# Scan's Gram products: the lower 64 rows only with their own 64 time columns, and the mask in two parts

## The edit

The lower rows' product moves only the columns that count, 64 of each kind, 128 in all, and writes only that quarter of PSUM. The mask is multiplied in two instructions: the upper 64 partitions in full (512 elements in each partition), and the lower 64 partitions for the columns 64..127 alone (256 elements).

```diff
                     for h, r in enumerate(hs):
-                        mm = pe.matmul(o[h][64:P].rearrange("p a (b t) -> p a b t", b=2), src[r, t1:t1 + 64],
-                                       ar[r, :, t1:t1 + 64].unsqueeze(2).broadcast_to([RHD, 2, 2, 64]),
+                        mm = pe.matmul(o[h][64:P, :, 64:P], src[r, t1:t1 + 64], ar[r, :, t1:t1 + 64],
                                        start=True, stop=True)
...
-                    return v.tensor_tensor(gm[:, 2 * h:2 * h + 2, 2 * P * n:2 * P * (n + 1)],
-                                           psum[:, 2 * n + h, :].rearrange("p (c t) -> p c t", c=2),
-                                           mask.unsqueeze(1).broadcast_to([P, 2, 2 * P]), ALU.mult)
+                    dst = gm[:, 2 * h:2 * h + 2, 2 * P * n:2 * P * (n + 1)]
+                    src = psum[:, 2 * n + h, :].rearrange("p (c t) -> p c t", c=2)
+                    v.tensor_tensor(dst[0:64], src[0:64], mask[0:64].unsqueeze(1).broadcast_to([64, 2, 2 * P]),
+                                    ALU.mult)
+                    late = lambda x: x[64:P].rearrange("p c (a t) -> p c a t", a=2)[:, :, :, 64:P]
+                    return v.tensor_tensor(late(dst), late(src), late(mask.unsqueeze(1))
+                                           .broadcast_to([64, 2, 2, 64]), ALU.mult)
```

## What the kernel has to compute

```python
def step(S, inp):
    r_t, w_t, k_t, v_t, a_t, b_t = inp
    sa = jnp.einsum('bhvk,bhk->bhv', S, a_t)
    S = (S * w_t[:, :, None, :] + sa[..., None] * b_t[:, :, None, :]
         + v_t[..., None] * k_t[:, :, None, :])
    return S, jnp.einsum('bhvk,bhk->bhv', S, r_t)
...
_, y = lax.scan(step, jnp.zeros((B, H, N, N), F32), xs)
```

## Where the time went without the edit

| | |
|---|---|
| median of 3 runs | 2859.67 us (2857.73 to 2863.03) |
| the profiled execution, its own time | 2861.01 us |
| its span, first to last instruction | 2859.0 us |
| TensorE busy | 2823.2 us, 99% |
| VectorE busy | 1717.7 us, 60% |
| ScalarE busy | 1226.9 us, 43% |
| mean granted TensorE clock | 0.998 |

### One profiled run, no edit

How to read it: one execution, slowest core, us unless ns; L and a number is a source line. 1 busy time by engine, 2 the same in 40 slices (tenths; PEclk the granted TensorE clock), 3 DMA queues, 4 the chain that set the end, 5 groups by cost and what they waited for, 6 DMA issues and landing times.

```text
span 2859.0 us, 49983 instructions
## 1 busy us (share of the span) xinstructions
PE 2823.2 (99%) x20901; PEld 2494.8 (87%) x20901; DVE 1717.7 (60%) x2507; ACT 1226.9 (43%) x1828; POOL 53.1 (2%) x102
## 2 busy tenths in 40 slices
PE   9999999999999999999999999999999999999999
PEld 8999878888888888899788888999998888888887
DVE  6467747666556544654666665766666666565444
ACT  5355544333333444543543443554453333333443
POOL 1000000000000000000000000000000000000000
PEclk9999999999999999999999999999999999999999
DMA  7566455555555555455434335545555555555554
GB/s 246 191 168 180 148 177 162 191 178 189 190 184 183 191 191 190 155 177 163 119 105 125 105 96 162 133 120 192 182 178 188 188 190 177 191 191 163 190 191 147
DMA packets 370319, 484.97 MB, mean 170 GB/s; under 512 B 12360, under 2 KB 181655, under 8 KB 370151
## 3 DMA queue, kind: packets, MB, share of 16 engines
q1 hardware_dynamic: 362752, 471.49, 52.6%
q0 software_dynamic: 4112, 7.88, 1.0%
q10 hardware_dynamic: 3302, 3.39, 0.4%
HBM read 475.70 MB, written 7.01 MB: 169 GB/s over the span
## 4 chain that ended last, share of the span: by engine, by line
PE 89%; DVE 7%; ACT 2%; issue 1%; DMA 1%; DVEq 0%; SPq 0%; ACTq 0%
PE psum L353 20%; PE psum L355 10%; PE psum L565 6%; PE psum L357 5%; PE psum L359 5%; PE psum L358 5%; PE psum L569 5%; PE psum L567 5%; PE psum L694 4%; PE psum L696 4%; PE psum L695 4%; PE psum L763 3%; PE psum L762 3%; PE psum L764 3%; DVE w_lo L343 3%
## 5 line engine op out<-in xcount | busy, mean ns | idle before, releaser
L343 DVE TENSOR_TENSOR w_lo<-w_raw,w_hi 128x1024 fp32r<-128x1024 f32 x728 | 859.6, 1222 | 817.0 <-ACT w_hi L334 817.0
L334 ACT ACTIVATE w_hi<-w_raw 128x1024 fp32r<-128x1024 f32 x728 | 733.0, 1054 | 1160.0 <-PE psum L355 587.1
L353 PE MATMUL psum<-act,w_hi 128*128 128x512 f32 x2816 | 989.8, 394 | 5.1 <-DVE w_lo L343 2.6
L355 PE MATMUL psum<-act,w_lo 128*128 128x256 f32 x2816 | 790.8, 281 | 0.0
L353 PEld LDWEIGHTS psum<-act,w_hi 128*128 128x128 f32 x2816 | 529.6, 188 | 132.4 <-DVE w_lo L343 12.1
L355 PEld LDWEIGHTS psum<-act,w_lo 128*128 128x128 f32 x2816 | 530.1, 188 | 0.1
L357 PE MATMUL psum<-act,w_hi 128*128 128x256 f32 (+3 forms) x1360 | 387.9, 285 | 3.5 <-DVE w_lo L343 3.5
L565 PE MATMUL psum<-act,w_hi 128*128 128x256 f32 (+1 forms) x1280 | 387.5, 303 | 0.3 <-issue 0.3
L359 PE MATMUL psum<-act,w_lo 128*128 128x256 f32 (+3 forms) x1360 | 387.1, 285 | 0.0
L358 PE MATMUL psum<-act,w_hi 128*128 128x256 f32 (+3 forms) x1360 | 387.0, 285 | 0.0
L569 PE MATMUL psum<-act,w_lo 128*128 128x256 f32 (+1 forms) x1280 | 360.9, 282 | 0.0
(11 more groups left out here) (397 smaller groups left out, 2767.7 us busy)
## 6 DMA issues: line engine op xcount, KB each, us to landing
w_raw<-w_in SPq DMA_DIRECT2D x128, 1024.0 KB, 5.8
w_raw<-w_down SPq DMA_DIRECT2D x88, 1024.0 KB, 5.1
w_raw<-w_gate_up SPq DMA_DIRECT2D x88, 1024.0 KB, 5.1
w_raw<-w_gate SPq DMA_DIRECT2D x44, 1024.0 KB, 5.2
w_raw<-w_up SPq DMA_DIRECT2D x44, 1024.0 KB, 5.2
w_raw<-w_out SPq DMA_DIRECT2D x16, 1024.0 KB, 5.3
w_raw<-w_o SPq DMA_DIRECT2D x16, 1024.0 KB, 5.0
w_raw<-w_branch_a SPq DMA_DIRECT2D x8, 1024.0 KB, 5.1
```

What stands on the lines that cost most here:

```text
L334: nc.scalar.activation(w_hi[:, s % 2, 2 * h:2 * h + 2, 0:wd], w_raw[:, s % RAW, 2 * h:2 * h + 2, 0:wd], ACT.Copy).then_inc(hi_ready, 1)
L343: nc.vector.tensor_tensor(w_lo[:, s % 2, 2 * h:2 * h + 2, 0:wd], w_raw[:, s % RAW, 2 * h:2 * h + 2, 0:wd], w_hi[:, s % 2, 2 * h:2 * h + 2, ...
L353: pe.matmul(dst.rearrange("p (h n) -> p h n", h=2), w1, both_parts, start=first, stop=False, skip_group_check=True)
L355: return pe.matmul(dst[:, 0:n], w0, act_hi[:, k, tok], start=False, stop=last, skip_group_check=True)
```

## Expected

TensorE, busy 2823.2 of 2859.0 us, was taken as the bound. Waits for masks, 4.5 us, less 0.4 us from the shorter product gave 4.1 us on 2859.7: 2863.8 us, range 2859.3 to 2868.0.

## On the chip

Run time stayed within half a per cent, up by 0.17%.

The changed kernel takes 2864.01 us (median of 22 runs) where the kernel before takes 2858.72 (22 runs): ratio 1.0017, 95% interval 1.0011 to 1.0023, that is 3.1 to 6.6 us slower. The forecast was 4.1 us slower. The profiled execution took 2862.18 us, its span is 2860.2 us.

What follows compares the result with a forecast made beforehand.

Steps and rivals of the forecast that it cites:

- TensorE's gain: Scan's 32 Gram groups: shortening L1880 saves only its 0.01 us stagger per group, 0.4 us in all.
- The rival of the columns in full: Gram groups: saved columns of L1880 return 8.6 us against 4.5 lost, time 2855.6 us; chance 0.05.
- What a mask costs more: VectorE: second part 0.42 us plus pauses and lost overlap; 0.57 us, or 0.46 where L2368 or L2372 follows.
- The hold: VectorE: instruction starting in another 32-partition group waits for earlier ones; 0.03 us pauses, 0.08 us lost overlap per mask.
- The rival without a hold: VectorE masks: each costs 0.42 us more, overlap stays; eight pairs lose 2.9 us, time 2862.2 us; chance 0.17.
- Where it meets TensorE: TensorE waits at L1947 for `x64t` and L1958 for `v128`; eight pairs lose 4.5 us; first two masks free.
- the forecast's own rule and rooms: Per pair, larger of first extra minus slack before L1947 and both extras minus slack before L1958; slack 0.18 to 0.78.
- Hidden after all?: Scan's inner steps: new VectorE waits replace TensorE's 2.9 us of "issue" stalls, time 2859.3 us; chance 0.08.
- The time: Whole kernel: 4.1 us longer than the three-run median 2859.7, so 2863.8 us, 0.14% more; chance 0.55.

Runs made afterwards that it cites:

- the short product alone: Kernel before with the lower rows' product on 128 columns and the mask left as one multiplication; ratio to before 0.9997 (0.9988 to 1.0006).
- the mask cut by columns: Changed kernel, mask parts: columns 0..63 on partitions 0 to 63, then columns 64..127 on all 128; ratio to the kernel before 1.0002.
- the second multiplication on the same partitions: Kernel before plus, after each whole mask, an unused 256-element multiplication on partitions 0 to 63; ratio to before 1.0002 (0.9993 to 1.0011).
- the doubled second part: Changed kernel with each mask's second part done once more into unread spare memory; ratio to the kernel before 1.004 (1.0026 to 1.0054).
- the split mask alone: Kernel before with the mask in two instructions and the product still at 256 columns; ratio to before 1.0012 (1.0003 to 1.0021).

## Review

### Why the prediction was right

- **TensorE's gain.** Forecast 0.4 us; measured 0.62 us with the short product alone, 0.66 with the mask cut by columns and 0.76 in the changed kernel. In all three 31 groups gain 0.013 us each, 0.41 together, and the one that comes apart gains 0.21, because there the columns do count (0.58 to 0.37 us). The rest is the pause inside that group, which differs from trace to trace. The rival of the columns in full is refuted by the short product alone.
- **What a mask costs more.** Forecast 0.57 and 0.46 us. The second part takes 0.43 (0.42 forecast), the pause ahead of it is 0.01 us, not 0.03, that behind it 0.01 too at masks (1,0) and (1,1) (0.03 behind mask (0,1)), and the lost overlap of 0.08 us and the longer follower are as read. That makes about 0.55 and 0.43 us. One follower was better than I thought: `v128` begins at partition 64 as the second part does, and starts before its end. From the second pair after:

```profile
1454.01 0.43 DVE L2312 TENSOR_TENSOR arena<-psum,tab 64x256 f32<-64x256 f32 x1
1454.36 0.29 DVE L2375 COPY arena<-psum 64x128 f32<-64x128 f32 x1
```

  1454.01 + 0.43 is 1454.44, and the copy starts at 1454.36. There the mask costs some 0.1 us less. The forecast gave `v128` a pause of its own. In these pairs (2, 6 and 8) the loss falls at L1947, so this changes nothing in the sum.
- **The hold.** By the Trainium skill (VectorE: DVE Perf Modes, "Two Vector instructions with no wait between them") an instruction is held until every earlier one has finished when an input or its output starts in another group of 32 partitions than the last one in that memory. The masks of all these runs agree: with the pauses after (0.01 to 0.03 us), with the overlap at `v128` (0.08 us), and with the second multiplication on the same partitions, which lost 1.6 us instead of 4.1. The rival without a hold would have had 2.9 us.
- **Where it meets TensorE.** All eight pairs lose within 0.07 us of the forecast, 4.1 us against 4.5; the sum is 9% high, by the price of a mask. With 0.55 and 0.43 us the forecast's own rule and rooms give 0.58, 0.32, 0.97, 0.62, 0.48, 0.32, 0.58 and 0.31, together 4.2 us. Masks (0,0) and (0,1) are free, shown by splitting them alone. That the room is used up once and then every delay counts was shown by the doubled second part.
- **Hidden after all?** TensorE's "issue" waits are 2.9 us after as before; they did not shrink to make up. Between traces they range from 1.2 to 2.9 us, and not with the new waits: the split mask alone has 1.6 us of them with the full loss, the mask cut by columns 1.6 with no loss. What moves them is open.
- **The time.** Forecast 2863.8 us, measured 2864.0. That the two agree within 0.2 us is luck. The forecast put 4.1 us on a base of 2859.7, the median of three runs; the median of 22 is 2858.7, and the measured difference is known to 3.1 to 6.6 us. In the traces the scan is 3.1 us longer, 1.0 less than the forecast: 0.4 of it because the mask was priced too high, the rest because the groups and the "issue" stalls gave back more than 0.4 us.

### What to carry to other kernels

Where these matmuls ran in quarters of the array beside each other, only the longest counted (0.58 us with two of four shortened, 0.59 before): look from the group's first start to the next product's start, not at the records' durations. An addition to an engine that is idle for a third of the time was free in front of a pause and not free in a chain of copies: take the room at each waiting instruction, pair by pair, and compare it with the sum of the delays ahead of it. When a VectorE instruction is cut in two, cut it so that both parts begin at the same partition: here that cost TensorE nothing, and the other cut 4.1 us.

### What was not expected of the hardware

- The second pass of an fp32 product in one quarter did not wait for the longer first pass in the quarter beside it. After the change the second passes of L1880 start 0.17 us after the group's first record, ahead of those of L1878 at 0.27 us, though L1878 stands first in the program (records taken singly; the timeline above merges them). TensorE's semaphore behind the last L1880 still comes when it did, 0.71 us after the group's first start in both traces, as read at the second group of the first pair.
- An instruction that follows one on other partitions is also longer itself, by more than the 0.01 us of the forecast: L552 takes 0.69 us behind a second part and 0.67 behind one that begins where it does (means of 19 each).
- The hold seems to reach past an instruction in between. In three pairs the transposes L2348 come right behind the second part of mask (0,0); there the first part of mask (0,1) starts 0.03 us after the transposes' end and takes 0.68 us. In the other five a side slot of VectorE stands between, and it starts 0.08 us before their end and takes 0.65. These transposes read only PSUM, so the last to read from SBUF was the second part of mask (0,0), its table from partition 64; that fits the hold as told above, but no run was made to test it.
